# First mixer's inner layer norm: squares summed to every partition, the power taken on 128x256

### What does this kernel compute?

```python
def conformer_conv(h, w_in, b_in, w_dw, b_dw, ln_g, ln_b, w_out, b_out):
    a, g = jnp.split(h @ w_in + b_in, 2, axis=-1)
    u = a * jax.nn.sigmoid(g)
    u = causal_depthwise_conv(u, w_dw) + b_dw
    u = jax.nn.silu(layer_norm(u, ln_g, ln_b))
    return u @ w_out + b_out
# layer_norm: (x - mean) * rsqrt(mean((x - mean)**2) + 1e-5) * g + b, over the 1024 features
```

### What was edited?

The sum of squares now uses the full matrix of ones as the stationary operand and the squares as 256 moving columns, so that it stands on all 128 partitions. VectorE makes the variance on 128x256 into a free temporary, Pool takes the power on 128x256, and VectorE multiplies by it from there. The two broadcasting products on TensorE and their semaphore are gone.

```diff
-        var, rsd = small[:, 212:214], small[:, 214:216]
+        var_rows, rsd_rows = tmpA[:, 0, :], tmpA[:, 1, :]
 ...
                 for f in range(KC):
                     pe.wait_ge(*at("a_sq", f))
-                    for t in range(2):
-                        ins = pe.matmul(WB[2 + t][:, 0:1], sqA[:, f, t * P:(t + 1) * P], ones[:, 0:1], start=f == 0, stop=f == KC - 1)
+                    ins = pe.matmul(WB[1][:, 0:T], ones[:, :], sqA[:, f, :], start=f == 0, stop=f == KC - 1)
                 ins.then_inc(*mark("a_sq_sum", 0))
                 for kc in range(4, KC):
                     ada(1, 0, kc)
-                pe.wait_ge(*at("a_rsd", 0))
-                for t in range(2):
-                    ins = pe.matmul(WB[0][:, t * P:(t + 1) * P], rsd[:, t:t + 1].to_broadcast([P, P]), ident, start=True, stop=True)
-                ins.then_inc(*mark("a_rsd_rows", 0))
                 spread(0, 0, WB[2:4])
 ...
                 ve.wait_ge(*at("a_sq_sum", 0))
-                for t in range(2):
-                    ve.tensor_scalar(var[:, t:t + 1], WB[2 + t][:, 0:1], 1.0 / D, EPS, ALU.mult, ALU.add).then_inc(*mark("a_var", t))
-                ve.wait_ge(*at("a_rsd_rows", 0))
+                ve.tensor_scalar(var_rows, WB[1][:, 0:T], 1.0 / D, EPS, ALU.mult, ALU.add).then_inc(*mark("a_var", 0))
+                ve.wait_ge(*at("a_rsd", 0))
                 for f in range(KC):
-                    ve.tensor_tensor(accA[:, f, :], accA[:, f, :], WB[0][:, 0:T], ALU.mult).then_inc(*mark("a_unit", f))
+                    ve.tensor_tensor(accA[:, f, :], accA[:, f, :], rsd_rows, ALU.mult).then_inc(*mark("a_unit", f))
 ...
-                po.wait_ge(*at("a_var", 1))
-                po.tensor_tensor(rsd, var, nhalf.to_broadcast([P, 2]), ALU.pow).then_inc(*mark("a_rsd", 0))
+                po.wait_ge(*at("a_var", 0))
+                po.tensor_tensor(rsd_rows, var_rows, nhalf.to_broadcast([P, T]), ALU.pow).then_inc(*mark("a_rsd", 0))
```

### What did one profiled run look like?

The page is one execution under the profiler, slowest core; times in us unless marked ns, Lnnn a source line. Parts: engine busy times, 40 slices in busy tenths (PEclk is TensorE's granted clock), DMA queues, the critical chain, the costliest instruction groups (busy, mean ns, idle before and its releaser), DMA issues.

```text
span 2505.0 us, 37491 instructions
## 1 busy us (share of the span) xinstructions
PE 2416.0 (96%) x14914; PEld 1737.9 (69%) x14915; DVE 1423.6 (57%) x2520; ACT 909.9 (36%) x1610; POOL 310.7 (12%) x377
## 2 busy tenths in 40 slices
PE   7999999998999999998899999999999999999998
PEld 4664444443785444443588899988888889998887
DVE  6563333232775333332466786676676678666667
ACT  3541111110333111111244475554444447544443
POOL 0210001000000001000000123430010012244001
PEclk9989999999998999999999999999999999999999
DMA  9999999999888999999946554444644755444471
GB/s 397 368 387 408 420 419 419 417 419 420 289 331 354 419 420 419 419 419 419 371 164 231 173 176 152 142 141 163 230 167 158 246 181 186 135 140 148 136 268 51
DMA packets 245426, 708.85 MB, mean 283 GB/s; under 512 B 11266, under 2 KB 163458, under 8 KB 189186
## 3 DMA queue, kind: packets, MB, share of 16 engines
q1 hardware_dynamic: 244818, 705.54, 74.0%
q10 hardware_dynamic: 432, 0.88, 0.1%
HBM read 705.33 MB, written 1.05 MB: 282 GB/s over the span
## 4 chain that ended last, share of the span: by engine, by line
PE 75%; DMA 11%; DVE 6%; issue 3%; ACT 3%; POOL 1%; SPq 0%; DVEq 0%; ACTq 0%; POOLq 0%
PE w L1424 14%; PE y L1178 11%; PE w L1171 11%; DMA ring<-in_e_w_up_dram 10%; PE w L1096 8%; PE w L1442 7%; PE w L1170 5%; PE w L1099 4%; DVE wsp L1816 2%; PE y L1478 2%; PE w L1371 2%; PE y L972 1%; ACT wsp L1806 1%; ACT arena L3084 1%; DMA ring<-in_ada_w_dram 1%
## 5 line engine op out<-in xcount | busy, mean ns | idle before, releaser
L1816 DVE TENSOR_TENSOR wsp<-ring,wsp 128x1024 fp32r<-128x1024 f32 x452 | 559.4, 1247 | 278.1 <-ACT wsp L1806 277.1
L1806 ACT CAST wsp<-ring 128x1024 fp32r<-128x1024 f32 x452 | 468.4, 1048 | 260.8 <-PE w L1171 97.9
L1424 PE MATMUL w<-ring,arena 128*64 128x512 f32 x2048 | 461.6, 599 | 38.1 <-DMA ring<-in_e_w_up_dram 38.1
L1424 PEld LDWEIGHTS w<-ring,arena 128*64 128x64 f32 x2048 | 147.9, 137 | 304.6 <-issue 298.0
L1171 PE MATMUL w<-hx,wsp 128*128 128x512 f32 x1344 | 348.1, 391 | 0.0
L1171 PEld LDWEIGHTS w<-hx,wsp 128*128 128x128 f32 x1344 | 246.9, 189 | 44.3
L1096 PE MATMUL w<-hx,wsp 128*128 128x256 f32 x1984 | 263.2, 285 | 2.4 <-ACT arena L3048 1.7
L1096 PEld LDWEIGHTS w<-hx,wsp 128*128 128x128 f32 x1984 | 245.8, 191 | 15.0 <-issue 8.1
L1178 PE MATMUL y<-wsp,zsp 128*128 128x512 f32 x1008 | 245.5, 392 | 3.9 <-DVE wsp L1816 2.2
L2957 ACT ACTIVATE ht<-w 128x256 f32<-128x256 f32 x64 | 40.1, 626 | 573.2 <-PE w L1424 573.2
L2391 DVE TENSOR_TENSOR ht<-w,ht 128x256 f32<-128x256 f32 x64 | 39.5, 618 | 354.8 <-ACT ht L2957 354.8
(11 more groups left out here) (380 smaller groups left out, 2967.9 us busy)
## 6 DMA issues: line engine op xcount, KB each, us to landing
ring<-in_e_w_gate_dram SPq DMA_DIRECT2D x128, 1024.0 KB, 13.4
ring<-in_e_w_up_dram SPq DMA_DIRECT2D x128, 1024.0 KB, 14.6
ring<-in_e_w_down_dram SPq DMA_DIRECT2D x108, 1024.0 KB, 13.4
ring<-in_ffn_in_dram SPq DMA_DIRECT2D x88, 1024.0 KB, 7.0
ring<-in_ada_w_dram SPq DMA_DIRECT2D x48, 1024.0 KB, 13.4
ring<-in_w_in_dram SPq DMA_DIRECT2D x48, 1024.0 KB, 5.3
ring<-in_ffn_out_dram SPq DMA_DIRECT2D x44, 1024.0 KB, 7.1
ring<-in_b_w_in_dram SPq DMA_DIRECT2D x12, 1024.0 KB, 10.3
```

The lines of the kernel that those rows point to most:

```text
L1424: ins = pe.matmul(b[64 * c:64 * c + 64, :], xg[:, u, kc, x0:x0 + CAP], r4[:, k, :, 256 * c:256 * c + 256], start=kc == 0, stop=kc == KC - 1)
L1806: ac.copy(shaped(halves(i)[0], u.shape), u.cut(ring[:, u.piece % NSLOT, :])).then_inc(*mark("w_high", i))
L1816: ve.tensor_tensor(shaped(lo, u.shape), u.cut(ring[:, u.piece % NSLOT, :]), shaped(hi, u.shape).bitcast(F32), ALU.subtract).then_inc(*mark ...
```

### What were the times without the change?

| what | value |
|---|---|
| median of three runs (lowest, highest) | 2505.9 us (2502.89, 2506.16) |
| profiled execution, its span | 2506.82 us, 2505.0 us |
| busy share: PE, DVE, ACT, POOL | 96%, 57%, 36%, 12% |
| weights moved, mean | 708.85 MB, 283 GB/s |
| GB/s in the slices (62.6 us each) from 250 to 626 us | 408 to 420 |
| VectorE's multiplication by the spread result, L2066 | 8 tiles in 2.74 us |
| Pool, plain subtraction on 128x256 in this mixer, L3160 | 946 ns mean of 12 |
| Pool, power on 128x1, L3143 | 20 times, 547 ns shortest, 986 ns median |

### Faster or slower?

Slower: a run takes 1.4% more time than it did.

The median is 2540.95 us (2539.14 to 2542.32, four runs) against 2504.39 us before (four runs). The ratio, taken over fast runs, is 1.0141, with a 95% interval of 1.0128 to 1.0154, so the kernel is 32 to 39 us slower; the two medians lie 36.6 us apart. The profiled execution took 2540.89 us, its span is 2539.1 us.

What follows compares the result with a forecast made beforehand. Pool's power on 256 columns was to decide, at an estimated 42 us, 36 us beyond the slack. The sum was 2505.9 + 36 - 2 = 2540 us, 8 times in 10 between 2506 and 2553 us.

Steps and rivals of the forecast that it cites:

- The price per column: Pool's power on the wide variance: 0.16 us for each further column, an estimated 42 us over 256 columns.
- The doubt that wide tiles would run faster per column: Pool's power: if wide tiles run several times faster per column, the loss is only 5 to 15 us.
- The slack: Between the variance (near 131.5 us) and first silu (138.19 us): the power may take about 6.3 us for nothing.
- The wide sum: Sum of squares on TensorE: 16 records of 256 columns take 3.8 us, against 3.73 us for 32 narrow ones.
- The full clock behind it: TensorE behind the wide products: the clock may stay full, ending the modulation products up to 1.6 us earlier.
- The stream: Weight stream behind the norm: its queue may cover 2 or 3 us of the delay; nothing later gives it back.

### Why was the prediction right?

The main cause of the 35 us is Pool's power on 128x256. It took 41.15 us where the power on 128x2 had taken 0.71 us, and the norm's multiplication, silu, the output product and the weight stream all waited for it. With the wide sum kept and only Pool's operation changed to a multiplication of the same operands, the values coming from a square root and a reciprocal, Pool's instruction took 0.61 us and the kernel 2504.15 us, a ratio of 0.9995 (0.9985 to 1.0005) to the kernel before.

- **The price per column.** The forecast took 0.16 us for each further column from the difference between two powers in the old trace, on one and on two columns, and got 42 us. In kernels where Pool took the power of 32, 128 and 256 columns (the others by square root and reciprocal) its instruction took 5.44, 20.75 and 41.15 us. The steps are 0.158 us a column from 2 to 32, and 0.159 from there to 128 and on to 256. The doubt that wide tiles would run faster per column was unfounded. That so thin a base held is in part luck: the same power on one column took 0.55 us in 8 of its 20 occurrences and 0.98 to 0.99 us in the 12 later ones, and with one of those in its place the difference to the 0.71 us of two columns is negative. No run shows what sets the two durations apart.
- **The slack.** The forecast gave the power 6.3 us for nothing, since silu had been held back by the modulation products and the table load. With Pool's power on 32 columns (5.44 us) the kernel took 2505.90 us, a ratio of 0.9999 (0.9990 to 1.0009). With it on 128 columns the first silu moved 14.6 us for 20.75 us of power, and with 256 columns 34.9 us for 41.15 us. All fit a slack near 6.2 us that is taken off once.
- **The wide sum.** It was to cost TensorE nothing, and took 3.72 us against 3.73. The full clock behind it was to end the modulation products up to 1.6 us earlier; they took 3.64 instead of 5.34 us, and the granted clock in the stretches read there is 1.00 instead of 0.59. This is hidden behind the power in the changed kernel. With Pool multiplying instead, the time from the start of the sum of squares to the next norm's power (the stretch, in what follows) was 1.7 us shorter, which the kernel's time, uncertain by 2.5 us, can't show.
- **The stream.** The forecast let its queue cover 2 or 3 us of the shift and nothing later give it back. The DMA engines' share from 120 to 240 us fell from 0.96 to 0.67, 34.8 us of work lost, and from 250 to 600 us the stream ran at 419 GB/s before and after. The stretch grew by 37.5 us and the kernel by 32 to 39 us; with the power on 128 columns the stretch grew by 16.1 us and the kernel by 11.5 to 20. So cover of some 2 us is possible, not shown.
- **A term that was missing.** TensorE sat idle for 38.67 us, and its granted clock was at 0.50 when the output product began: its first 24 records in the chain that ended last took 8.30 instead of 5.74 us. The stretch thus grew by 34.9 us until the first silu and by 2.6 us of lower clock, 37.5 us in all, where 36 were forecast. The price, slightly high, and the clock, left out, partly cancel. That 2540 us were forecast and 2540.95 measured is closer than the working deserves: it started from 2505.9 us, while the four runs before have a median of 2504.39 us, so the rise was forecast as 34 us and the medians rose by 36.6 us.

### What carries over to other kernels?

A per-element operation on Pool has to be priced by operation and columns, not by the tile's shape: subtract the times of two small ones of the same operation in the trace, and multiply by the columns. Look first whether such an instruction has one duration: here one column took 0.55 us in some places and 0.99 us in others, and one run with the power on 32 columns (5.44 us) gives the price without that doubt. Spreading a result over 128 partitions before a costly function leaves the columns to be paid, here 256 instead of 2; apply the function to the compact form and spread afterwards. Where the wide form is wanted, a square root on ScalarE (0.42 us, and 1.28 us of table load) and a reciprocal on VectorE (1.75 us) did here what took Pool 41.15 us, in a time when both engines waited anyway; silu's own table had to be loaded again behind it, which the path had held before as well.

### What did the runs show of the hardware?

- Pool's power costs 0.158 to 0.160 us for each further column from 2 to 256. On 128x256 it took 41.15 us, 67 times the 0.61 us of a multiplication of the same operands.
- Behind 3.73 us of products that stream one column, TensorE's granted clock was 0.59 (from 132.3 to 136.1 us), although TensorE was recorded as busy throughout; behind 256-column products in 3.72 us it was 1.00 (from 132.3 to 134.6 us).
- Behind 2.02 us of idle time TensorE's output product ran at a granted clock of 1.00. Behind 3.03 us the clock was 0.64 over the next 4.7 us, and behind 38.67 us it was 0.50 for the first 4.75 us. The first 24 records took 5.72, 7.33 and 8.30 us.
- VectorE's multiplication of two operands in SBUF took 418 to 420 ns a tile (median), but the longest of the eight took 968 ns in the changed kernel and 985 ns with Pool's power on 32 columns; in both, subtractions of Pool ran during the group. With Pool multiplying instead, where VectorE started 1.5 us ahead of silu and was nearly done at Pool's first subtraction, none took over 426 ns. The Trainium skill ("GPSIMD Engine Reference", section "Key points") says that Pool shares its SBUF interfaces with VectorE and names instructions with two SBUF inputs; the rows agree, but no run isolated it.
